# Moving the sample caches to their outputs in the paged sample stage instead of prompt attention

## The chip, the cores and the metric

The kernel runs on one NeuronCore of a Trainium2 chip. The metric is the device time of one execution in microseconds; the median of three runs counts. The engines are TensorE (PE, with its weight loads PEld), VectorE (DVE), ScalarE (ACT), GpSimd (POOL) and SyncE (SP); SP here only issues DMAs. All DMAs of the core run on its 16 DMA engines.

## The reference

One layer of a hybrid decoder, for a prompt of 512 tokens and for 8 sample sequences of 4 new tokens each, that have 2048 past tokens. Mixer A is sparse attention over paged rows (compressed blocks, selected blocks, a window of 512); mixer B is dilated attention with windows of 128, 512 and 2048. A projection goes ahead of them, gates, an output projection, and a mixture of experts follow. Among the outputs are the window caches of the sample sequences, moved on by the new tokens:

```python
win_all = jnp.concatenate([cache_nsa_win[l], jnp.stack([k_w, v_w], axis=2)], axis=1)
win_s.append(win_all[:, -n_w:])
...
buf = jnp.concatenate([dil_caches[g][l], jnp.stack([k, v], axis=2)], axis=1)
dil_s[g].append(buf[:, -n_buf:])
```

So each output cache is the input cache without its first 4 rows, and the 4 new rows behind them. The old rows are plain copies from HBM to HBM: for each sequence 4088 KB (window 2048), 1016 KB (512), 248 KB (128) and 508 KB (window of mixer A). Nothing else in the kernel reads these outputs.

## The kernel before

The program is a sequence of blocks; in a block every engine has its own list of instructions, ordered by semaphores, and the next block begins when all are through. In order of time: loads and norm, the projection (`project`), the finishing of the rows (`finish_rows`), prompt attention in `prompt_nsa` and `prompt_dilated`, then the sample stages `sample_queries`, `sample_dilated`, `sample_nsa`, then `mix`, `route`, `experts`, `finish`. The first blocks of attention are written out step by step; `sample_dilated` and `sample_nsa` are loops of two iterations with four sequences in each.

**The moves.** `move_cache` (L577 to L586) issues one DMA on SP that copies a sequence's old rows and counts on `s_moved`. In `prompt_nsa` SP first loads a table and places small values, then moves the large cache (`cache_dil_w2048`), two sequences for each of the four head pairs (L990 to L993), each pair after the semaphore `s_qt`. In `prompt_dilated` it moves the three smaller caches (L1200 to L1205), four sequences for each of two head pairs, after `s_s`. The last block, `finish`, waits for `s_moved` to reach 16 times 32 (L2801).

**The paged stage, `sample_nsa`.** GpSimd gathers the rows of one sequence from the pages with an indirect DMA (`gather`, L1804 to L1823): 128 partitions of 32 KB into one of two buffers of `sn_raw`, sequence b into buffer b % 2. It counts on `s_raw[b % 2]`. Gathers 0 and 1 of an iteration are issued when the iteration before has used up its rows; gather 2 when sequence 0 is through its transposes, its arranging copies and the copy of values (`s_tp`, `s_arr`, `s_v`; the last is ScalarE's copy at L1921), and gather 3 in the same way after sequence 1. In this text gathers and moves are numbered by sequence, 0 to 7; the second iteration has 4 to 7.

TensorE, for each sequence: transposes of the selected keys from `sn_raw` (L1846) with their scores (L1853), then the compressor, for four parts kg: transposes of the arranged rows (L723), and a hidden product of 16 matmuls for each part (L732), then small products. VectorE, for each sequence: copies of keys and scores, then for each part kg the copy of half of the transposed rows into `sn_xT` (L762) and after it one arranging copy from `sn_raw` (L1947):

```python
def next_arrangement(kg):
    if kg < 2:
        arrange(b, kg + 2)
    elif b < 3:
        arrange(b + 1, kg - 2)
```

So behind the third copy of sequence b stands the first arranging copy of sequence b + 1, which waits for the gather of b + 1; and behind that stands the fourth copy of sequence b, for which TensorE's fourth hidden product of sequence b waits. After the four sequences come the softmax and the value products of all four together. SP has no instructions in this block. `mix` begins with SP's loads of its weights and gates (L2093 and on).

Of the kernel before, what the change touches and what calls it, by code (L numbers as in the profile page):

```python
# [12 lines left out]
TP, BS, SS = 512, 8, 4  # L13
# [117 lines left out]
class Program:  # L131
# [663 lines left out]
    def prompt_nsa(self, rows, qrot, kcT, vc, spare, oT):  # L795
# [8 lines left out]
        PAIRS = NH // 2  # L804
        U = 2 * NT
# [12 lines left out]
        with ExitStack() as s:  # L818
# [20 lines left out]
            s_qt = self.sem("pn_q_transposed")  # L839
# [7 lines left out]
            s_s = self.sem("pn_scores_ready")  # L847
# [9 lines left out]
            with nc.Block() as block:  # L857
# [126 lines left out]
                @block.sync  # L984
                def _(sp):
                    sp.dma_start(self.ks[:, :], self.c["sample"]).then_inc(s_ks, 16)
                    sp.wait_ge(s_z, 1)
                    for i in range(NT):
                        sp.dma_start(vcz[32 * i:32 * i + NC, i, :], vc[:, :]).then_inc(s_vz, 16)
                    for c in range(PAIRS):  # L990
                        sp.wait_ge(s_qt, c + 1)
                        for j in range(BS // PAIRS):
                            self.move_cache(sp, "cache_dil_w2048", "dil2048_sample", BS // PAIRS * c + j)  # L993
                    sp.wait_ge(s_ks, 16)

                @block.gpsimd
# [152 lines left out]
    def prompt_dilated(self, rows, spare, oT):  # L1149
# [7 lines left out]
        PAIRS = DH // 2  # L1157
        U = 3 * NT
# [11 lines left out]
        with ExitStack() as s:  # L1170
# [13 lines left out]
            s_s = self.sem("pd_scores_ready")  # L1184
# [12 lines left out]
            with nc.Block() as block:  # L1197
                @block.sync
                def _(sp):
                    for c in range(PAIRS):  # L1200
                        sp.wait_ge(s_s, U * c + 1)
                        for j in range(BS // PAIRS):
                            for src, dst in (("cache_dil_w512", "dil512_sample"), ("cache_dil_w128", "dil128_sample"),
                                             ("cache_nsa_win", "nsa_win_sample")):
                                self.move_cache(sp, src, dst, BS // PAIRS * c + j)  # L1205
                    sp.wait_ge(self.s_rows_out, 16 * self.n_rows_out)

                @block.gpsimd
# [530 lines left out]
    def sample_nsa(self, oT):  # L1739
# [8 lines left out]
        with ExitStack() as s:  # L1748
# [27 lines left out]
            s_raw = [self.sem(f"sn_raw_loaded{j}") for j in range(2)]  # L1776
# [24 lines left out]
            with nc.Block() as block:  # L1801
                @block.gpsimd
                def _(pool):
# [23 lines left out]
                    with pool.Fori(0, 2) as i:  # L1827
                        gather(i, 0)
                        gather(i, 1)
                        gather(i, 2)  # L1830
                        gather(i, 3)

                @block.tensor
                def _(pe):
# [1217 lines left out]
```

## Time and profile before

| | us |
|---|---|
| median of 3 runs | 1422.72 |
| lowest and highest | 1420.65, 1423.31 |
| the profiled execution | 1413.15 |
| its span on the core | 1411.1 |
| prompt attention (both blocks) | 350 to 543 |
| sample queries and dilated sample attention | 544 to 656 |
| paged stage | 659 to 964 |
| mix, route, experts, finish | 965 to 1411 |

How to read it: times in the rows count from the span's start. In a table by windows, "busy (x)" is the busy time of an engine and its number of instructions in that stretch, PEclk the mean clock that TensorE was granted as a share of full speed, "DMA share" the busy share of the 16 DMA engines. A DMA's issue is short; "to landing" is the time from the issue until all of its data have arrived. A wait is put down to what ended it.

### The profile page before, as it was taken

What the parts mean: (1) busy time and instruction counts of PE and PEld (TensorE: products, weight loads), DVE (VectorE), ACT (ScalarE), POOL (GpSimd) and SP (SyncE); (2) the same over time, 40 slices, a digit from 0 to 9 for tenths busy, and PEclk for the clock granted to TensorE, in tenths of its full rate; (3) what the DMA queues carried; (4) which work ended last, traced back from release to release, by engine and by line L of the source; (5) the groups of instructions that cost most, each with busy time, mean ns of one, the idle gap of its engine ahead of it and who ended that gap; (6) DMA issues with size and microseconds to landing.
All of it is one profiled execution on the core that took longest, in us unless ns stands there. A gap on an engine that the chain in (4) does not pass through costs nothing. (4 is left out here: it accounts for less than half of the span.)

```text
span 1411.1 us, 21060 instructions
## 1 busy us (share of the span) xinstructions
PE 1122.8 (80%) x8362; PEld 823.6 (58%) x8362; DVE 496.1 (35%) x976; ACT 303.6 (22%) x714; POOL 162.0 (11%) x207
## 2 busy tenths in 40 slices
PE   2999997999788898674899589956999299888760
PEld 2999997999455554562678467745745233333220
DVE  6333333242566674432232433342322511100105
ACT  4000002311444562210232213320011011111102
POOL 0600006000233342000000000000000011110100
PEclk9999998999689997776899689977999599999885
DMA  8122222463999483582350503206641969999945
GB/s 242 40 92 98 76 83 39 144 181 110 337 331 317 143 271 120 209 327 87 152 209 31 239 2 135 105 0 227 238 185 41 372 272 425 424 424 423 424 173 194
DMA packets 74639, 280.18 MB, mean 199 GB/s; under 512 B 16772, under 2 KB 45216, under 8 KB 61728
## 3 DMA queue, kind: packets, MB, share of 16 engines
q1 hardware_dynamic: 66144, 231.55, 44.8%
q0 software_dynamic: 5824, 42.48, 7.6%
q10 hardware_dynamic: 2592, 5.05, 1.0%
q8 instruction: 56, 0.92, 0.3%
q14 instruction: 23, 0.19, 0.0%
HBM read 264.80 MB, written 69.53 MB: 237 GB/s over the span
## 5 line engine op out<-in xcount | busy, mean ns | idle before, releaser
L2614 PE MATMUL ex_up_ps<-ex_w_up,ex_hT 128*64 128x512 f32 x512 | 128.6, 660 | 26.1 <-DMA ex_w_up<-in_expert_w_up 25.0
L122 PE MATMUL proj_acc<-w_in_upper,hT_upper 128*128 128x328 f32 x352 | 112.2, 319 | 13.7 <-DVE w_in_rest L116 7.0
L732 PE MATMUL sn_hp<-sn_xT,cmp_w 128*128 128x127 f32 x1024 | 118.3, 275 | 0.0
L732 PEld LDWEIGHTS sn_hp<-sn_xT,cmp_w 128*128 128x128 f32 x1024 | 116.2, 192 | 0.0
L124 PE MATMUL proj_acc<-w_in_upper,hT_rest 128*128 128x328 f32 x352 | 110.9, 315 | 0.0
L2614 PEld LDWEIGHTS ex_up_ps<-ex_w_up,ex_hT 128*64 128x64 f32 x512 | 43.0, 151 | 100.5 <-issue 92.3
L123 PE MATMUL proj_acc<-w_in_rest,hT_upper 128*128 128x328 f32 x252 | 80.1, 318 | 0.0
L122 PE MATMUL merge_ps<-hT_upper,merge_w_upper 128*128 128x272 f32 x256 | 75.8, 296 | 5.1 <-DVE merge_w_rest L116 5.1
L122 PEld LDWEIGHTS proj_acc<-w_in_upper,hT_upper 128*128 128x128 f32 x352 | 67.1, 191 | 15.3 <-issue 14.7
L123 PE MATMUL merge_ps<-hT_rest,merge_w_upper 128*128 128x272 f32 x256 | 74.9, 293 | 0.0
L124 PE MATMUL merge_ps<-hT_upper,merge_w_rest 128*128 128x272 f32 x256 | 74.7, 292 | 0.0
L124 PEld LDWEIGHTS proj_acc<-w_in_upper,hT_rest 128*128 128x128 f32 x352 | 67.0, 190 | 0.0
L2709 DVE TENSOR_TENSOR ex_act<-ex_silu,ex_up_ps 128x256 f32<-128x256 f32 x16 | 6.7, 422 | 156.3 <-ACT ex_silu L2665 156.3
L2635 PE MATMUL ex_down_ps<-ex_w_down,ex_actT 128*64 128x512 f32 x256 | 58.4, 598 | 1.3 <-ACT ex_actT L2675 1.3
L2146 PE MATMUL mx_ps<-mx_w_out,mx_mixT 128*128 128x512 f32 x128 | 56.2, 595 | 1.0 <-DVE mx_products L2237 1.0
L122 PEld LDWEIGHTS merge_ps<-hT_upper,merge_w_upper 128*128 128x128 f32 x256 | 49.4, 193 | 5.5 <-DVE merge_w_rest L116 5.3
L2134 PE MATMUL mx_ps<-oT,mx_w 128*128 128x272 f32 x192 | 45.7, 402 | 8.4 <-DMA mx_w<-in_w_branch_dil 8.4
L123 PEld LDWEIGHTS merge_ps<-hT_rest,merge_w_upper 128*128 128x128 f32 x256 | 49.5, 193 | 0.0
L124 PEld LDWEIGHTS merge_ps<-hT_upper,merge_w_rest 128*128 128x128 f32 x256 | 49.5, 193 | 0.0
L1004 POOL TENSOR_TENSOR qrot_and_spare<-qrot_and_spare,pn_stats 128x256 f32<-128x256 f32 (+3 forms) x32 | 40.1, 1253 | 79.7 <-DVE pn_stats L1071 79.6
L123 PEld LDWEIGHTS proj_acc<-w_in_rest,hT_upper 128*128 128x128 f32 x252 | 48.3, 192 | 0.0
L2134 PEld LDWEIGHTS mx_ps<-oT,mx_w 128*128 128x128 f32 x192 | 37.4, 196 | 16.3 <-DMA mx_w<-in_w_branch_dil 8.5
(439 smaller groups left out, 1890.0 us busy)
## 6 DMA issues: line engine op xcount, KB each, us to landing
ex_w_up<-in_expert_w_up SPq DMA_DIRECT2D x32, 2048.0 KB, 28.2
ex_w_down<-in_expert_w_down SPq DMA_DIRECT2D x32, 1024.0 KB, 30.5
out_dil_sample<-in_cache_dil_w SPq DMA_DIRECT2D x8, 4088.0 KB, 25.5
sd_kv<-in_cache_dil_w SPq DMA_DIRECT2D x16, 1024.0 KB, 12.0
w_in_chunk<-in_w_in SPq DMA_DIRECT2D x11, 1312.0 KB, 5.9
merge_w<-in_w_in SPq DMA_DIRECT2D x16, 512.0 KB, 5.1
out_dil_sample<-in_cache_dil_w SPq DMA_DIRECT2D x8, 1016.0 KB, 10.8
merge_gates_scratch<-qT_dil ACTq DMA_DIRECT2D x16, 272.0 KB, 4.4
```

Source lines behind the costliest of these rows:

```text
L122: pe.matmul(out, a[0], b[0], start=first, stop=False)
L123: pe.matmul(out, a[0], b[1], start=False, stop=False)
L124: return pe.matmul(out, a[1], b[0], start=False, stop=last)
L732: ins = pe.matmul(b["hp"][kg % 2][:, 0:n - 1], self.w1[:, kg // 2, j, :], b["xT"][:, kg % 2, j % 8, j // 8:j // 8 + n - 1], start=j == 0, ...
L1004: pool.tensor_tensor(part, part, bc(st[:, k % 8, 3, :], 2, [P, 2, n]), ALU.mult).then_inc(s_sc, 1)
L2134: ins = pe.matmul(ps[:, 4 * (m % 2) + 2 * p + half, 0:HT], w[:, c0 + k, m * P:(m + 1) * P], oT[:, c0 + k, half * HT:(half + 1) * HT], star ...
L2146: ins = pe.matmul(ps[:, n % 3, :], mixT[:, k, t * P:(t + 1) * P], wo[:, k, half * 512:(half + 1) * 512], start=k == 0, stop=k == KD - 1)
L2614: ins = pe.matmul(up_ps[r, q, :], hT[:, q, c, r], wu[slot][:, u, c, :], start=c == 0, stop=c == KD - 1)
L2635: ins = pe.matmul(dn_ps[r, half, :], aT[:, q, c, r], wd[slot][:, u, c, half * 512:(half + 1) * 512], start=c == 0, stop=c == 1)
L2709: dve.tensor_tensor(ac[:, q, :], sl[:, q, :], up_ps[:, q, FF:2 * FF], ALU.mult).then_inc(s_ac, 1)
```

## The change

In `prompt_nsa` and `prompt_dilated` the moves and the semaphore waits ahead of them are taken out. In `sample_nsa` SP gets a program of its own: a loop of two iterations; in each, for b = 0 to 3, it waits until the rows of sequence 4i + b have landed, with the same count that TensorE and VectorE wait for, and then issues the four moves of that sequence, the large one first. The number of moves, their sizes and the last wait for `s_moved` stay the same; the sequence number in the address comes from the loop's register now. What SP waits for at the ends of the two prompt blocks (`s_ks`, `s_rows_out`) stays.

```diff
@@ prompt_nsa, sync
-                    for c in range(PAIRS):
-                        sp.wait_ge(s_qt, c + 1)
-                        for j in range(BS // PAIRS):
-                            self.move_cache(sp, "cache_dil_w2048", "dil2048_sample", BS // PAIRS * c + j)
                     sp.wait_ge(s_ks, 16)
@@ prompt_dilated, sync
-                    for c in range(PAIRS):
-                        sp.wait_ge(s_s, U * c + 1)
-                        for j in range(BS // PAIRS):
-                            for src, dst in (("cache_dil_w512", "dil512_sample"), ("cache_dil_w128", "dil128_sample"),
-                                             ("cache_nsa_win", "nsa_win_sample")):
-                                self.move_cache(sp, src, dst, BS // PAIRS * c + j)
                     sp.wait_ge(self.s_rows_out, 16 * self.n_rows_out)
@@ sample_nsa
+                @block.sync
+                def _(sp):
+                    MOVED = (("cache_dil_w2048", "dil2048_sample"), ("cache_dil_w512", "dil512_sample"),
+                             ("cache_dil_w128", "dil128_sample"), ("cache_nsa_win", "nsa_win_sample"))
+                    with sp.Fori(0, 2) as i:
+                        for b in range(4):
+                            sp.wait_ge(s_raw[b % 2], 32 * i + 16 * (b // 2) + 16)
+                            for from_cache, to_cache in MOVED:
+                                self.move_cache(sp, from_cache, to_cache, 4 * i + b)
```

## Rows read from the trace of the kernel before

**Rows 1.** The page, busy time (share of the span) and instructions of TensorE.

```profile
PE 1122.8 (80%) x8362; PEld 823.6 (58%) x8362; DVE 496.1 (35%) x976; ACT 303.6 (22%) x714; POOL 162.0 (11%) x207
```

**Rows 2.** Busy time by windows: prompt attention, dilated part, sequences 0 to 3 paged.

```profile
core 0: us, PE busy (x) PEld busy (x) DVE busy (x) ACT busy (x) POOL busy (x), PEclk, DMA share, GB/s
360.00:460.00 100.00, 83.53 (x676) 54.37 (x676) 62.53 (x198) 45.14 (x148) 32.74 (x28) 0.84 0.98 325
480.00:500.00 20.00, 15.15 (x106) 8.54 (x105) 13.31 (x42) 10.84 (x41) 4.80 (x6) 1.00 0.92 300
674.00:786.00 112.00, 104.23 (x776) 85.65 (x776) 34.63 (x59) 33.20 (x54) 2.31 (x5) 0.98 0.27 109
```

**Rows 3.** Longest wait of TensorE from 354 to 457: total us, times, longest.

```profile
PE pn_PT L932 <- DVE pn_pT L1078: 13.8, 8, 3.2
```

**Rows 4.** Timeline, sequences 0 and 1: start, us, instruction, [idle before].

```profile
674.58 1.97 PE L1846 MATMUL sn_tp<-ident,sn_raw 128*128 128x128 f32 x8 [14.19 <-DMA sn_raw<-in_cache_nsa_paged,page_rows]
...
718.43 0.69 DVE L1947 COPY sn_arranged<-sn_raw 128x1024 f32<-128x1024 f32 x1 [1.33 <-DMA sn_raw<-in_cache_nsa_paged,page_rows]
720.92 0.69 DVE L762 COPY sn_xT<-sn_tp 128x512 f32<-128x512 f32 x1 [1.80 <-PE sn_tp L723]
```

**Rows 5.** Timeline of SP: next DMA after the moves; first DMA of mixing.

```profile
543.88 1.98 SPq L1394 DMA_DIRECT2D sd_kv<-in_cache_dil_w  x4
...
965.27 0.38 SPq L2093 DMA_DIRECT2D mx_w<-in_w_branch_nsa  x1
```

**Rows 6.** Groups by shape, 355 to 457: busy us, mean ns, idle before.

```profile
L1004 POOL TENSOR_TENSOR qrot_and_spare<-qrot_and_spare,pn_stats 128x1024 f32<-128x1024 f32 x6 | 11.4, 1893 | 24.1 <-DVE pn_stats L1071 24.1
```

**Rows 7.** The same group from 457 to 480.

```profile
L1004 POOL TENSOR_TENSOR qrot_and_spare<-qrot_and_spare,pn_stats 128x1024 f32<-128x1024 f32 x2 | 3.8, 1894 | 1.1 <-DVE pn_stats L1071 1.0
```

**Rows 8.** SP's queue: packets, MB, engines' share; 353 to 480, 480 to 535.

```profile
q1 hardware_dynamic: 875, 35.53, 83.5%
...
q1 hardware_dynamic: 752, 13.48, 74.2%
```

**Rows 9.** GpSimd's DMA queue, 703 to 722, where gather 2 runs alone.

```profile
q0 software_dynamic: 144, 4.19, 54.9%
```

**Rows 10.** TensorE: third and fourth hidden products of sequences 0, 1, 6.

```profile
693.50 7.31 PE L732 MATMUL sn_hp<-sn_xT,cmp_w 128*128 128x127 f32 x64
...
721.09 7.31 PE L732 MATMUL sn_hp<-sn_xT,cmp_w 128*128 128x127 f32 x64
...
896.60 7.31 PE L732 MATMUL sn_hp<-sn_xT,cmp_w 128*128 128x127 f32 x64
```

**Rows 11.** Landing times of all eight gathers; the longest is gather 1.

```profile
DMA to landing us min/median/max: 13.0/14.0/21.3
```

**Rows 12.** Timeline of GpSimd: issues of gathers 1, 2, 4 and 7.

```profile
662.86 0.97 POOL L1823 DMA_INDIRECT sn_raw<-in_cache_nsa_paged,page_rows  x1 [0.81 <-POOL page_rows L1820]
...
704.16 0.96 POOL L1823 DMA_INDIRECT sn_raw<-in_cache_nsa_paged,page_rows  x1 [0.77 <-POOL page_rows L1820]
...
786.93 0.96 POOL L1823 DMA_INDIRECT sn_raw<-in_cache_nsa_paged,page_rows  x1 [0.77 <-POOL page_rows L1820]
...
879.69 0.96 POOL L1823 DMA_INDIRECT sn_raw<-in_cache_nsa_paged,page_rows  x1 [0.77 <-POOL page_rows L1820]
```

**Rows 13.** Expert row gathers: alone (1129 to 1137), beside weights (1165 to 1190).

```profile
q0 software_dynamic: 144, 0.20, 10.1%
ex_h<-h_scratch,token_table POOLq DMA_INDIRECT x1, 3.3
...
ex_h<-h_scratch,token_table POOLq DMA_INDIRECT x2, 14.4
```

**Rows 14.** Windows of 2 us after the first gather has landed.

```profile
676.00:678.00 2.00, 1.99 (x5) 0.32 (x3) 0.42 (x1) 0.59 (x1) 0.00 (x0) 0.50 1.10 475
678.00:680.00 2.00, 2.00 (x9) 0.75 (x9) 1.28 (x2) 0.08 (x1) 0.00 (x0) 0.99 0.83 360
```

**Rows 15.** Timeline of TensorE at the turn of the paged loop.

```profile
819.57 0.63 PE L1837 MATMUL sn_misc<-sample_place,sn_qT 128*128 128x32 f32 x2 [2.56 <-issue]
```

## The prediction

> **What bounds the kernel now.** I read the page first, then tables of busy time by stretch of the two stages that the diff touches, then waits, then single instructions. TensorE is busy for 80% of the span [rows 1], but the stages differ, so each is read alone. In the four head-pair turns of prompt attention the DMA engines are full (share 0.98 over 100 us) with the moves of the 2048-row cache, and TensorE is busy 83.5 us of the 100 at a mean granted clock of 0.84; in the first 20 us of the dilated part the moves fill 0.92 and the clock stands at 1.00; while sequences 0 to 3 are worked on in the paged stage TensorE is busy 104 of 112 us and the DMA engines are idle for three quarters [rows 2]. So the change takes work from a stretch where transfers are full and puts it where they are free, on average. The question is what waits for a transfer in either place.
>
> In prompt attention nothing does: while the moves run, the longest wait of TensorE is for a VectorE copy [rows 3], and the list of waits of that stretch has no entry that a DMA ended, on any engine. The paged stage hangs on transfers: TensorE and VectorE sat 14 us until the first gather had landed [rows 4], and the next gathers land just ahead of their use. All later stages follow this one, and its last instruction is followed at once by loads for the mixing stage on SP's queue [rows 5]: a microsecond lost here is lost at the end.
>
> **What is removed from prompt attention, and its worth.** 32 issues on SP (8 of 4088 KB, 24 smaller) and their traffic. SP has nothing behind them: its next DMA after them belongs to the block of the sample queries and is issued when that begins, at 543.9 [rows 5]. So the issues are worth nothing. The traffic could slow the engines; it doesn't by the rows: GpSimd's multiply of 128x1024 takes 1893 ns with the moves on and 1894 with them off [rows 6, 7], and the other shapes of that table agree as closely. Worth taken: 0. The bound on the gain is the half-clock time: 0.16 of 83.5 us is 13.4 us, if the moves held the clock down; I leave it out of the sum because the clock is 1.00 at a DMA share of 0.92 [rows 2].
>
> **What is added to the paged stage.** SP waits there for the pages of sequence b (4.19 MB in `sn_raw`) and then issues four moves of sequence b. Nothing else is queued on SP in that block, so the added waits and issues hold up nobody; the load falls on the 16 DMA engines, which the gathers of GpSimd's queue share.
>
> Size: the large moves filled 83.5% of 127 us for 35.5 MB, of which the eight moves are 33.5 MB: 106 x 33.5/35.5 / 8 = 12.5 us of all engines for one. The 24 smaller ones took 74.2% of 55 us, 5.1 us for each sequence [rows 8]. So one sequence's moves cost 17.6 us of all 16 engines, a gather 54.9% of 19 us = 10.4 us [rows 9], together 28.0 us; a sequence takes TensorE 27.6 us (693.50 to 721.09) [rows 10]. The engines would be just over full as long as sequences follow each other, and each set of moves starts when a gather has landed and the next are still to come.
>
> Slack: where a gather is late, VectorE stands at the arranging copy of the next sequence (L1947), and behind that in its queue is the copy of transposed halves (L762) that TensorE's fourth hidden product of the current sequence needs. These copies take 0.69 us each [rows 4], 1.4 together; the fourth product begins halfway through the 7.31 us pieces, at 697.2, 724.7 and 27.6 us after that, 752.3 [rows 10]. So gathers 1, 2, 3 must land by 695.8, 723.3 and 750.9. Now they land at 662.9 + 21.3 = 684.2, 704.2 + 14.0 = 718.2 and 704.2 + 27.6 + 14.0 = 745.8 [rows 11, 12]: slacks of 11.6, 5.1 and 5.1 us.
>
> How the engines divide themselves between a gather and moves no row shows for these sizes, so I bound it. **If the two share time equally**: gather 1, with some 6.5 us of engine time left at 674.5, lands 6.5 us later (690.7): no stall. The moves then have 11.1 + 17.6 us left, up to 719.4; gather 2 takes 10.4 us longer and lands at 728.6, 5.3 us too late. By then 1.2 us of older moves are left, so moves 2 run up to 747.4; gather 3, issued at 737.1, meets 10.3 us of them and lands at 737.1 + 14.0 + 10.3 = 761.4 against 756.2, 5.2 more. Sum 10.5 us. **If all moves issued earlier go first**: gather 1 lands 17.6 us later, at 701.8, 6.0 too late. Moves 1 run up to 719.4; gather 2, issued at 710.2, waits for 9.2 us of them: 733.4 against 729.3, 4.1 more. Gather 3, issued at 741.9, waits for 9.1 us of moves 2: 765.0 against 761.0, 4.0 more. Sum 14.1 us. **If gathers go first**: 0.
>
> The nearest rows are the row gathers of the expert stage: alone one lands 3.3 us after its issue, beside the stream of weights after 14.4, though its 144 packets bring 0.20 MB [rows 13]. So GpSimd's queue does not go first. 11 us for the 9 packets of an engine (144/16) is 1.2 us each; a move's packet (35.53 MB / 875 = 40.6 KB) is larger than those of the weights. I take 13 us, nearer the second end. The Trainium skill's "DMA: Bandwidth & Descriptors", section "Queues, rings and completion order", says that an engine goes round its queues packet by packet; with about as many move packets as gather packets in line, nearly all the moves would pass before the gather ends, and the sum would be near the upper end. The expert rows agree in direction and are rather worse than one for one.
>
> In the second loop iteration (sequences 4 to 7) the same arithmetic gives nothing: gather 4 is issued when sequence 3 and its softmax are under way (786.9, 13 us later then), after moves 3 have ended (765 + 17.6 = 783). Gather 5 is late by at most 17.6 us, against a need at 896.6 - 55.2 + 2.3 = 843.7 where it now lands near 810. Gather 6 (27.6 us before gather 7, 852.1) finds the moves of 4 and 5 done by about 842. Moves 6 run from 866.1 to 883.7, so gather 7, issued at 879.7, lands by 897.7 against a need at 898.9 [rows 10 to 12]. The last moves end near 915, 50 us before the mixing stage's loads.
>
> Two small terms. After a wait TensorE comes back slowly: the granted clock was still 0.50 some 2 us after the first gather had landed and 0.99 in the next 2 us [rows 14]. Three stalls of 4 to 6 us may each cost about half of 3.6 us; lateness before the last stall gives the moves more time and comes back there, so I add 1 us (0 to 5). And at the loop's turn TensorE waits 2.56 us for nothing but its own program [rows 15]; with moves 4 in flight that supply would share the DMA engines, 0 to 2.6 more, taken as 1 us.
>
> **Sum.** 13 + 1 + 1 - 0 = 15 us. The profiled execution took 1413.15 us (span 1411.1), 9.6 below the median of 1422.72; the stage does not depend on where that difference comes from. 1413 becomes 1428 profiled, and 1422.7 becomes about 1437.5.
>
> **The rivals.** *Gathers keep their pace*, because packets of the looped moves are smaller or the engines favour GpSimd's queue: then moves slip into the gaps and nothing stalls, 1422 to 1426, say 1423. Against it stand the expert rows; it decides where a gather lands less than 5.1 us late. *Prompt attention speeds up*: the moves, not the order of its steps, would hold the clock down there. Price up to 13.4 us; it ends on the faster side where the gain is above the stalls, say half the stalls against all of that gain: 1422.7 - 13.4 + 7 = 1416. For it speaks 0.84 against 1.00, against it the equal durations and the clock of 1.00 beside full moves. *A backlog that never drains*: one sequence's moves take clearly more than 17.6 us when issued with an address from the loop's register, then gather 4 and the mixing loads queue behind them; at 25 us each, 8 x 7.4 = 59 us more transfer, of which the gaps (75% of the stage idle now) take up two thirds: another 20 us, 1457.
>
> The Trainium skill's "TensorE: Matmul & The Clock Gate", section "HAM oscillation — how this bites in real kernels", says that waits for DMA between bursts of matmuls throw the clock back to half each time. By that rule each stall would cost about 2 us more and the sum would be 19 us, 1442. [rows 14] agree after a wait of 14 us; no row shows it for one of 4 us.
>
> **How the numbers follow.** Forecast 0.70; gathers keep pace 0.14; prompt attention speeds up 0.07; backlog 0.09. An execution is told from no change beyond 0.2% (2.8 us). Forecast and backlog are slower, except 0.03 of the forecast that ends inside 2.8 us: slower 0.76, same 0.17, faster 0.07. The range reaches from the gathers' rival (1423) to both upper ends, 14.1 + 5 + 2.6 = 22 us and a little more: 1447; outside it lie the backlog and the faster rival.
>
> **What would show it.** In prompt attention: the same length between head-pair turns, DMA idle. In the paged stage: DMA full from 674 to about 785, gathers 1 to 3 with 20 us and more to landing instead of 14, new waits of TensorE for the copy of L762, sequences 0 to 2 longer by 3 to 6 us each, 4 to 7 not. It is wrong if landings stay near 14 us, or if TensorE's clock in prompt attention rises to 1.00.

## The result

The changed kernel takes 1430.64 us (median) against 1421.06 us for the kernel before, measured side by side: a ratio of 1.0078 with a 95% interval of 1.0050 to 1.0106, that is 7 to 15 us slower, 11 in the middle. 1437.5 had been forecast, from 1422.7. Single executions of the kernel before lie between 1411.99 and 1424.14 us, so a difference of a few us shows in the ratio over many executions and not in one of them.

Four stretches, from the timelines of one execution of each kernel (1413.15 us before, 1428.95 us after; us):

| stretch | before | after |
|---|---|---|
| start to the first instruction of prompt attention | 349.8 | 357.1 |
| prompt attention and dilated samples, up to the issue of gather 0 | 310.8 | 308.5 |
| issue of gather 0 to the first load of mixing | 304.6 | 316.0 |
| from there to the end | 445.8 | 445.4 |

The first line lies ahead of everything that the diff touches. It differs between executions of one kernel as well (357.1 and 352.2 us in two traces of the changed kernel; 349.8 to 360.1 over all traces of this study), so it is no part of the change. That the profiled execution came out at 1428.95 us, where 1428 had been forecast, is therefore luck. The change's own cost stands in the third line, +11.4 us, the same as the ratio gives. The second is 2.3 us shorter, which two executions can't tell from nothing; an experiment below settles it.

The page of the changed kernel, TensorE's busy time (as [rows 1]) and the DMA engines' busy share in 40 slices:

```profile
PE 1126.9 (79%) x8360; PEld 828.4 (58%) x8362; DVE 495.7 (35%) x976; ACT 303.8 (21%) x714; POOL 162.2 (11%) x207
DMA  8122222453100002583988595814750969999945
```

TensorE does the same work. The DMA engines are now idle in slices 12 to 15, prompt attention, and busy in 20 to 22 (tenths 9, 8, 8), sequences 0 to 3 of the paged stage.

Busy time by windows of the changed kernel, as [rows 2]; the second begins, as there, at the landing of gather 0 (679.5 us here, 674.5 before), the third 1.5 us after TensorE's first new wait:

```profile
core 0: us, PE busy (x) PEld busy (x) DVE busy (x) ACT busy (x) POOL busy (x), PEclk, DMA share, GB/s
367.00:467.00 100.00, 83.68 (x688) 54.72 (x688) 63.81 (x203) 46.16 (x152) 33.42 (x28) 0.85 0.00 1
679.00:791.00 112.00, 99.55 (x714) 80.79 (x715) 34.06 (x57) 30.47 (x50) 2.29 (x4) 0.96 0.88 322
736.00:740.00 4.00, 3.97 (x24) 3.78 (x23) 0.00 (x0) 0.00 (x0) 0.00 (x0) 0.66 0.73 262
```

In prompt attention the DMA share fell from 0.98 to 0.00, and neither TensorE's busy time (83.53 before, 83.68 now) nor its granted clock (0.84, 0.85) moved. GpSimd's multiply, as [rows 6], by shape:

```profile
L1000 POOL TENSOR_TENSOR qrot_and_spare<-qrot_and_spare,pn_stats 128x1024 f32<-128x1024 f32 x6 | 11.4, 1894 | 24.4 <-DVE pn_stats L1067 24.4
```

1893 ns with the moves beside it, 1894 without. In the first 112 us of the paged stage's work the DMA engines went from 0.27 to 0.88 busy, and TensorE was busy for 5 us less of its 104.

The gathers of the changed kernel, landing times as [rows 11]:

```profile
DMA to landing us min/median/max: 13.0/20.0/33.3
```

The timeline of the changed kernel: gathers 2 and 3 are issued, SP starts a sequence's moves when its gather has landed (so that these issues follow the landings), VectorE and TensorE wait; at the bottom TensorE's turn of the loop, as [rows 15].

```profile
698.98 7.37 PE L732 MATMUL sn_hp<-sn_xT,cmp_w 128*128 128x127 f32 x64
...
701.24 2.07 SPq L584 DMA_DIRECT2D out_dil_sample<-in_cache_dil_w  x3
...
709.71 0.96 POOL L1813 DMA_INDIRECT sn_raw<-in_cache_nsa_paged,page_rows  x1 [0.77 <-POOL page_rows L1810]
...
733.09 0.69 DVE L1947 COPY sn_arranged<-sn_raw 128x1024 f32<-128x1024 f32 x1 [10.45 <-DMA sn_raw<-in_cache_nsa_paged,page_rows]
733.31 2.29 SPq L584 DMA_DIRECT2D out_dil_sample<-in_cache_dil_w  x3
...
734.51 5.46 PE L732 MATMUL sn_hp<-sn_xT,cmp_w 128*128 128x127 f32 x32 [4.15 <-DVE sn_xT L762]
...
743.33 0.96 POOL L1813 DMA_INDIRECT sn_raw<-in_cache_nsa_paged,page_rows  x1 [0.77 <-POOL page_rows L1810]
...
764.23 0.69 DVE L1947 COPY sn_arranged<-sn_raw 128x1024 f32<-128x1024 f32 x1 [7.97 <-DMA sn_raw<-in_cache_nsa_paged,page_rows]
...
765.65 3.83 PE L732 MATMUL sn_hp<-sn_xT,cmp_w 128*128 128x127 f32 x32 [1.68 <-DVE sn_xT L762]
...
834.00 0.63 PE L1837 MATMUL sn_misc<-sample_place,sn_qT 128*128 128x32 f32 x2 [4.43 <-issue]
...
840.63 0.37 PE L1846 MATMUL sn_tp<-ident,sn_raw 128*128 128x128 f32 x1 [0.86 <-issue]
```

Gather 1 lands 33.3 us after its issue (21.3 before) and TensorE just doesn't stand: its third and fourth products run as one piece at 698.98, as in [rows 10]. Up to VectorE's start gather 2 takes 23.4 us, gather 3 20.9; the piece splits, and the fourth product waits 4.15 and 1.68 us for the copy of L762. After the first of these waits it takes 5.46 us instead of 3.74: the clock in that window is 0.66. At the turn of the loop TensorE stands 4.43 and then 0.86 us for nothing that the trace names, 2.56 before.

How the DMA engines divide themselves between a gather (GpSimd's queue, q0) and moves (SP's queue, q1) the queues' rows show: packets, MB, engines' share. First 684 to 696, gather 1 beside the large move of sequence 0; then 718 to 730, gather 2 beside the end of the moves of sequence 1, the small caches above all:

```profile
q1 hardware_dynamic: 52, 3.40, 69.1%
q0 software_dynamic: 48, 1.51, 31.7%
...
q0 software_dynamic: 96, 3.15, 61.9%
q1 hardware_dynamic: 96, 1.81, 35.5%
```

In both stretches about as many packets of the one queue pass as of the other, 48 against 52 and 96 against 96, so the queues get one packet each in turn. The shares of time follow from the packets' sizes: 3.40 MB / 52 = 65 KB beside 31 KB left the gather a third of the engines, 19 KB beside 33 KB more than half. And gather 2 also begins late: its first packet starts 6.1 us after its issue, 1.7 in the kernel before.

So the 11.4 us of the stage are made of 5.8 us of waits for late gathers, 2.1 us of lower clock behind them (the intervals from gather 2 to 3 and 3 to 4 grew by 6.0 and 1.9 us, together 7.9), 2.7 us at the turn, and 0.8 us that I can't place.

### The profile page after: what moved, and what is told of

Its sections match the earlier page's. It is cut to its first block and busy times, and to the rows that moved or that the text cites. A ratio compares the mean times of both kernels' runs of the same rounds, so it can differ in the third digit from the quotient of the medians.

```text
span 1426.9 us, 21165 instructions
## 1 busy us (share of the span) xinstructions
PE 1126.9 (79%) x8360; PEld 828.4 (58%) x8362; DVE 495.7 (35%) x976; ACT 303.8 (21%) x714; POOL 162.2 (11%) x207
## 5 line engine op out<-in xcount | busy, mean ns | idle before, releaser
L2614 PE MATMUL ex_up_ps<-ex_w_up,ex_hT 128*64 128x512 f32 x512 | 126.5, 651 | 27.6 <-DMA ex_w_up<-in_expert_w_up 26.1
L122 PE MATMUL merge_ps<-hT_upper,merge_w_upper 128*128 128x272 f32 x256 | 78.9, 308 | 5.1 <-DVE merge_w_rest L116 5.1
L122 PEld LDWEIGHTS merge_ps<-hT_upper,merge_w_upper 128*128 128x128 f32 x256 | 52.3, 204 | 5.5 <-DVE merge_w_rest L116 5.3
L123 PEld LDWEIGHTS merge_ps<-hT_rest,merge_w_upper 128*128 128x128 f32 x256 | 52.4, 205 | 0.0
```

Of the source, the lines that this page charges most:

```text
L122: pe.matmul(out, a[0], b[0], start=first, stop=False)
L123: pe.matmul(out, a[0], b[1], start=False, stop=False)
L2614: ins = pe.matmul(up_ps[r, q, :], hT[:, q, c, r], wu[slot][:, u, c, :], start=c == 0, stop=c == KD - 1)
```

## The experiments

My theory: what the change costs is gathers that come late because moves are under way beside them, and something at the loop's turn; prompt attention gives nothing back. Rivals: prompt attention does get faster and hides a larger loss; the moved bytes slow the paged stage wherever they lie in it; the order of code and the loop on SP cost the time.

An overview first. From the timeline of one execution of each kernel: the time between the issues of gathers 2 and 3 and of 3 and 4 (27.6 and 55.2 where nothing stalls), of 5 and 6 (the loop's turn lies in it) and TensorE's wait at the turn. The ratio is that to the kernel before, with its 95% interval, over more executions; the kernels were timed in four sets, each with the kernel before beside them.

| kernel | ratio | 2 to 3 | 3 to 4 | 5 to 6 | wait at the turn |
|---|---|---|---|---|---|
| before | 1 | 27.59 | 55.18 | 63.24 | 2.56 |
| changed | 1.0078 (1.0050 to 1.0106) | 33.62 | 57.10 | 65.47 | 4.43 + 0.86 |
| e1_none | 1.0011 (0.9986 to 1.0036) | 27.59 | 55.17 | 61.21 | 2.36 |
| e2_late | 1.0039 (1.0004 to 1.0073) | 27.58 | 55.18 | 68.18 | 9.05 + 1.5 |
| e3_two | 1.0217 (1.0181 to 1.0252) | 37.22 | 68.13 | 65.42 | 6.76 + 1.1 |
| e4_4k | 1.0100 (1.0068 to 1.0132) | 29.14 | 55.18 | 61.51 | 2.81 |
| e5_clear_turn | 0.9991 (0.9970 to 1.0012) | 27.59 | 55.18 | 63.65 | 2.72 |
| e6_first_half | 1.0038 (1.0014 to 1.0062) | 33.65 | 57.07 | 61.57 | 1.97, for VectorE |
| e7_second_half | 1.0041 (1.0020 to 1.0063) | 27.59 | 55.18 | 63.59 | 5.97 |
| e8_large_only | 1.0019 (0.9998 to 1.0041) | 27.59 | 55.18 | 64.92 | 6.07 |
| e9_turn_only | 1.0150 (1.0115 to 1.0185) | 37.87 | 57.55 | 61.17 | 2.59 |
| e10_after_again | 1.0119 (1.0080 to 1.0158) | 33.57 | 56.80 | 72.63 | 7.97 + 3.48 |

The column "5 to 6" also carries the clock: the 128 products of L1890 in it took 5.43 us in the trace of before and 3.70 in that of the changed kernel. Differences of 2 us there mean little; the wait beside it means more.

**Without the moves (e1_none).** Their traffic is left out altogether.

```diff
-                    with sp.Fori(0, 2) as i:
-                        for b in range(4):
-                            sp.wait_ge(s_raw[b % 2], 32 * i + 16 * (b // 2) + 16)
-                            for from_cache, to_cache in MOVED:
-                                self.move_cache(sp, from_cache, to_cache, 4 * i + b)
+                    sp.wait_ge(s_raw[0], 16)
```

> The changed kernel with no moves anywhere: the old rows of the four sample caches are left out of the outputs, the new rows are written as before. What it asks: is prompt attention faster without the moves, and is the paged stage as long as in the kernel before once no move lies in it? My theory: prompt attention gains nothing, and all that the change costs comes from late gathers; so 1421 us (1418 to 1424), gathers 1, 2, 3 landing again about 21, 14 and 14 us after their issues, TensorE without a wait for the copy of transposed halves. Rival, prompt attention held down by the moves: up to 13 us faster, 1408 to 1415, and the changed kernel would then hide a loss of 20 us and more in the paged stage. Rival, something other than the moves costs the 10 us (the order of code, the loop on SP): 1428 to 1432.

Measured: 1419.77 us, ratio 1.0011 (2 us faster to 5 us slower). Windows of prompt attention and of the first four sequences (gather 0 lands at 677.3 here), and the gathers' landings:

```profile
362.00:462.00 100.00, 83.96 (x687) 54.75 (x687) 63.89 (x203) 46.53 (x153) 33.64 (x29) 0.85 0.00 1
677.00:789.00 112.00, 104.67 (x774) 85.80 (x774) 34.57 (x59) 32.81 (x53) 2.29 (x4) 0.98 0.27 109
```

```profile
DMA to landing us min/median/max: 12.9/14.1/21.2
```

Prompt attention without moves is not faster: from its first instruction to the issue of gather 0 this kernel takes 312.0 us, the kernel before 310.8. The paged stage without moves is that of before. The rival of a faster prompt attention falls, as its bound of 13.4 us is 2 us at most by the interval. What the change costs comes with the moves or with SP's loop that issues them, which this kernel leaves out as well; e5_clear_turn below has both and tells them apart.

**The same moves one gather later (e2_late).**

```diff
-                            sp.wait_ge(s_raw[b % 2], 32 * i + 16 * (b // 2) + 16)
+                            if b < 3:
+                                sp.wait_ge(s_raw[(b + 1) % 2], 32 * i + 16 * ((b + 1) // 2) + 16)
```

> The changed kernel, but the moves of sequence b wait for the gather of sequence b+1 (those of the last sequence of an iteration follow at once behind those of the third). The same bytes in the same stage, begun one gather later. My theory, that only a gather which is outstanding while moves run comes late: gather 1 lands alone (684); the moves begun there take 17.6 us and are done near 702, before gather 2 is issued at 704; gather 2 lands after 14 us; of the next moves about 4 us are left when gather 3 is issued, which lands 2 to 4 us late against a slack of 5. No stall, 1421 to 1424 us. Rival, that 6 MB of moves for each sequence slow the stage wherever in it they lie (the engines' own accesses, or more transfers than the stage has room for): as the changed kernel, 1430 to 1433.

Measured: 1425.77 us, ratio 1.0039 (1 to 10 us). Gather 2 lands 14.1 us after its issue as forecast, gather 3 after 18.7, a little later than I had said but inside its slack: both intervals of the first iteration are those of before, and TensorE has no wait for the copy of L762. But 5.5 us remain, and the timeline shows where:

```profile
821.37 2.12 SPq L584 DMA_DIRECT2D out_dil_sample<-in_cache_dil_w  x3
...
824.52 1.06 PE L1899 MATMUL sn_hp<-sample_place,sn_o_masked 128*128 128x16 f32 x8 [2.24 <-DVE sn_o_masked L2010]
834.63 0.63 PE L1838 MATMUL sn_misc<-sample_place,sn_qT 128*128 128x32 f32 x2 [9.05 <-issue]
```

SP begins the moves of sequence 4 at 821.4; TensorE finishes the first iteration at 825.6 and stands 9.05 us before the first product of the second. So the loss of the first kind is gone, and one of a second kind, which I had taken as 1 us, is larger than in the changed kernel. The expectation of no loss was wrong for that reason.

**Two sequences behind each gather (e3_two).**

```diff
-                    with sp.Fori(0, 2) as i:
-                        for b in range(4):
-                            sp.wait_ge(s_raw[b % 2], 32 * i + 16 * (b // 2) + 16)
-                            for from_cache, to_cache in MOVED:
-                                self.move_cache(sp, from_cache, to_cache, 4 * i + b)
+                    for b in range(4):
+                        sp.wait_ge(s_raw[b % 2], 16 * (b // 2) + 16)
+                        for j in (2 * b, 2 * b + 1):
+                            for from_cache, to_cache in MOVED:
+                                self.move_cache(sp, from_cache, to_cache, j)
```

> The changed kernel with the moves of two sequences behind each of gathers 0 to 3 and none in the second iteration: twice the load beside the gathers that came late. It tells apart how a gather and moves divide the DMA engines. If they share the time equally, a gather beside moves takes at most 10.4 us more, however many moves are queued: landings near 33, 24 and 24 us, stalls of 0 to 2, 5 and 5 us, perhaps 5 more for gather 6, since the moves last until about 865; 1434 to 1440 us. If moves issued earlier go first, each gather waits for up to 35 us of them: stalls of some 23, 19 and 19 us, 1475 to 1490 us. The changed kernel itself, with 33.3, 23.5 and 21.0 us, speaks for the first.

Measured: 1448.39 us, ratio 1.0217 (26 to 36 us). Timeline, issues of gathers 2 and 3 and VectorE's start after them:

```profile
703.85 0.97 POOL L1813 DMA_INDIRECT sn_raw<-in_cache_nsa_paged,page_rows  x1 [0.77 <-POOL page_rows L1810]
...
730.02 0.69 DVE L1947 COPY sn_arranged<-sn_raw 128x1024 f32<-128x1024 f32 x1 [13.24 <-DMA sn_raw<-in_cache_nsa_paged,page_rows]
741.07 0.96 POOL L1813 DMA_INDIRECT sn_raw<-in_cache_nsa_paged,page_rows  x1 [0.77 <-POOL page_rows L1810]
770.15 0.69 DVE L1947 COPY sn_arranged<-sn_raw 128x1024 f32<-128x1024 f32 x1 [16.16 <-DMA sn_raw<-in_cache_nsa_paged,page_rows]
```

26.2 and 29.1 us: far from the 49 that 35 us of moves going first would give (14 + 35), a little over the 24.4 of an equal share. By the queues' rows gather 2 had 39.7% of the engines from its issue to its landing and the moves 62.0% (144 packets and 180), gather 3 36.5% and the moves 63.2% (144 and 215). So moves queued earlier do not pass as a block; the engines are divided, in the moves' favour. The total was above my 13 to 18 us: TensorE waited 16.8 us for the two gathers, since with the slack of 5 us used up every further us is its own; at the turn of the loop it stood 5.3 us longer than before; and the intervals of the table hold 6 us more behind the stalls.

**Moves in packets of 4 KB (e4_4k).**

```diff
         flat = "b w c h d -> b (w c h d)"
+        if src.shape[1] == 2048:
+            half = "b (x two y) -> (b x) two y"
+            for h in range(2):
+                sp.dma_start(dst.rearrange(flat)[bass.ds(b, 1), 0:n].rearrange(half, two=2, y=2 * row)[:, h],
+                             src.rearrange(flat)[bass.ds(b, 1), SS * row:w * row].rearrange(half, two=2, y=2 * row)[:, h]
+                             ).then_inc(self.s_moved, 16)
+            return
         sp.dma_start(
```

> The changed kernel, but each move of the 2048-row cache is issued as two moves of alternating 4 KB pieces (pairs of rows), so that its packets are 4 KB and not some 60 KB; bytes, places and order are the same. If the DMA engines took a gather's and the moves' packets in turn, one for one, the gather's 32 KB packets would lose little to packets of 4 KB: landings near 22, 15 and 15 us, no stall, 1421 to 1424 us. If they divide the time between the two queues whatever the packets, landings and time stay as in the changed kernel, 1430 to 1433 us. If 4 KB pieces take clearly longer for the same bytes, the moves' own landings grow beyond 17 us and the backlog reaches the second iteration: 1440 and more. My guess is between the first two, 1426.

Measured: 1432.68 us, ratio 1.0100 (10 to 19 us). Timeline: gather 2's issue and landing, SP at the moves of sequences 1 and 2, TensorE's only wait of this kind and its start on mixing:

```profile
701.55 32.07 SPq L591 DMA_DIRECT2D out_dil_sample<-in_cache_dil_w  x2
...
703.17 0.96 POOL L1820 DMA_INDIRECT sn_raw<-in_cache_nsa_paged,page_rows  x1 [0.77 <-POOL page_rows L1817]
...
723.69 0.69 DVE L1954 COPY sn_arranged<-sn_raw 128x1024 f32<-128x1024 f32 x1 [7.58 <-DMA sn_raw<-in_cache_nsa_paged,page_rows]
725.12 3.83 PE L739 MATMUL sn_hp<-sn_xT,cmp_w 128*128 128x127 f32 x32 [1.28 <-DVE sn_xT L769]
...
982.54 27.78 PE L2141 MATMUL mx_ps<-oT,mx_w 128*128 128x272 f32 x109 [20.00 <-DMA mx_w<-in_w_branch_dil]
```

The same start in the kernel before:

```profile
972.09 28.28 PE L2134 MATMUL mx_ps<-oT,mx_w 128*128 128x272 f32 x116 [8.39 <-DMA mx_w<-in_w_branch_dil]
```

Two of my three cases came true in part, and the total fell into the range of the remaining one for another reason than that case had. The gathers come through earlier: 20.5 us for gather 2 and 18.9 for gather 3 instead of 23.4 and 20.9, one stall of 1.28 us, the whole paged stage 304.4 us as before. But the bytes move more slowly (262 GB/s in the 112 us from the landing of gather 0, 322 in the changed kernel), SP itself stands up to 32 us in two issues, and the backlog reaches the mixing stage, for whose weights TensorE waits 11.6 us longer than in the kernel before. From its first load to the end this kernel takes 459.5 us instead of 445.8. This is the rival of a backlog that never drains, with another cause than the one I gave it. The Trainium skill's "DMA: Bandwidth & Descriptors", "Queues, rings and completion order", has an engine take its queues in turn by packets; these rows agree in direction, as gathers gain when the moves' packets get smaller, but 32 KB against 4 KB still left gather 2 6.5 us late. The packets of the changed kernel, 48 against 52 and 96 against 96, agree with it in number. Here the engines weren't even full while gather 2 was outstanding (52.1% gather, 22.6% moves), so turns by packet don't explain all of its lateness, and since SP also issued the moves more slowly, the run doesn't separate smaller packets from fewer bytes beside the gather.

**One gather later, and a clear turn of the loop (e5_clear_turn).** e2_late with one wait more:

```diff
+                            if b == 0:
+                                sp.wait_ge(s_S[3], 4 * i + 1 + CREDIT)
```

> The kernel with the moves one gather later, and one wait more: the first moves of each iteration also wait until TensorE has scored the fourth quarter of that iteration's first sequence, so that none are issued just ahead of TensorE's turn of the loop. In the kernel with the later moves TensorE stood 9.1 us at that turn for nothing that the trace names (2.4 us without moves), with four moves issued 4 us ahead of it; the gathers there cost next to nothing. If that wait is TensorE's own instructions coming late behind moves, it falls to 2.4 to 2.6 us and the kernel takes as long as the one without moves, 1419 to 1422 us. If it belongs to something else in the stage (the gathers of the second iteration, the older moves), it stays and the time is 1425 to 1427 us.

Measured: 1419.0 us, ratio 0.9991 (4 us faster to 2 slower). TensorE at the turn:

```profile
829.32 0.63 PE L1840 MATMUL sn_misc<-sample_place,sn_qT 128*128 128x32 f32 x2 [2.72 <-issue]
```

All 48 MB are moved in the paged stage, by the loop on SP, and it costs nothing. That takes away the rivals of the bytes and of SP's loop, and shows the two places where moves do cost: beside a gather that they make later than its slack (gathers 3 and 7 land after 18.8 and 19.3 us here, still inside it), and just ahead of TensorE's turn.

The second wait is TensorE's instructions arriving late. DMA queues around the turn of e1_none (816 to 823) and of e10_after_again (826 to 837), packets, MB, share of the engines:

```profile
q8 instruction: 2, 0.03, 2.0%
```

```profile
q1 hardware_dynamic: 133, 3.58, 94.5%
...
q8 instruction: 1, 0.02, 0.6%
```

Without moves two packets of the instruction queue pass in 7 us; with moves filling the engines one passes in 11 us. The queue's rows don't say for which engine, but the times of the packets do. In all twelve traces one of them ends 1.3 to 1.6 us before TensorE's first product of the second iteration. Where no large move is queued, that packet starts no later than 0.2 us after the end of the first iteration's last product (817.09 after 817.01 in the kernel before, 826.70 after 826.59 here). Behind queued large moves it starts 1.9 to 6.4 us after it, and TensorE's wait is longer by about as much:

| kernel | last product ends | packet starts, ends | first product | wait |
|---|---|---|---|---|
| before | 817.01 | 817.09, 818.05 | 819.57 | 2.56 |
| changed | 829.57 | 831.50, 832.46 | 834.00 | 4.43 |
| e10_after_again | 828.48 | 833.77, 834.90 | 836.45 | 7.97 |
| e2_late | 825.58 | 831.95, 833.10 | 834.63 | 9.05 |
| e4_4k | 815.49 | 815.58, 816.78 | 818.30 | 2.81 |

In e4_4k moves are under way at the turn too (the engines 0.47 busy in that wait), with the large cache in packets of 4 KB, and the packet isn't late.

**The halves (e6_first_half, e7_second_half).** One half of the sequences is moved in the paged stage at the change's places, the other in prompt attention as before. The first half (the second one has 32 and 4 for the two zeros, and the other sequences in prompt attention):

```diff
+                    for b in range(4):
+                        sp.wait_ge(s_raw[b % 2], 0 + 16 * (b // 2) + 16)
+                        for from_cache, to_cache in MOVED:
+                            self.move_cache(sp, from_cache, to_cache, 0 + b)
```

> The changed kernel with only sequences 0 to 3 moved in the paged stage, at its places there; those of sequences 4 to 7 stay in the two stages of prompt attention, as in the kernel before. By the trace of the changed kernel the late gathers of the first iteration cost 4.2 and 1.7 us of waits and about 2 us of lower clock behind them, and the wait at the turn of the loop 1.9 us that the moves of sequence 4 bring. So here 8 us: 1428 to 1430, and 2.4 to 2.6 us at the turn of the loop. If late gathers do not add to the end (given back later), 1421 to 1423.

> The other half: sequences 4 to 7 are moved in the paged stage, 0 to 3 in the two stages of prompt attention. I expect no TensorE wait for a late gather, 4 to 5 us instead of 2.4 at the turn of the loop, and in all 2 to 4 us: 1422 to 1425. If the cost went with the bytes moved in the stage it would be half of what the change costs, 1426, in this and in the other half alike.

Measured: 1425.7 us, 1.0038 (2 to 9 us), and 1426.2 us, 1.0041 (3 to 9 us); 5.4 and 5.8 us, which add up to the 11.1 of the whole change in its first measurement. TensorE's waits for the copy in the first half (total, times, longest), and its turn in the second:

```profile
PE sn_hp L732 <- DVE sn_xT L762: 5.8, 2, 4.2
```

```profile
828.29 0.63 PE L1848 MATMUL sn_misc<-sample_place,sn_qT 128*128 128x32 f32 x2 [5.97 <-issue]
```

The first half has the stalls and no wait of that kind at the turn; the second has the turn and no stall above 0.4 us. Equal halves are also what a cost by bytes would give, but e5_clear_turn excludes that. The first half came out lower than the 8 us of its two intervals (inside the interval), the second higher than my 2 to 4; its trace is from one of its quickest executions and shows 3.4 us at the turn.

**Only the large cache (e8_large_only).** The three smaller ones stay in prompt attention.

```diff
-                    MOVED = (("cache_dil_w2048", "dil2048_sample"), ("cache_dil_w512", "dil512_sample"),
-                             ("cache_dil_w128", "dil128_sample"), ("cache_nsa_win", "nsa_win_sample"))
+                    MOVED = (("cache_dil_w2048", "dil2048_sample"),)
```

> The changed kernel with only the 2048-row cache moved in the paged stage; the three smaller ones stay in the dilated part of prompt attention. A sequence's moves are then 12.5 us of all DMA engines instead of 17.6, with a gather 22.9 of the 27.6 us that a sequence takes TensorE. If a gather beside moves gets half of the engines' time, as the changed kernel's landings say: gather 1 lands near 33 us after its issue as before, 2 near 18 and 3 near 15 us, stalls of 0 to 2 us in all; with 2 to 4 us at the turn of the loop 1423 to 1426. If it is the beginning of moves, not their length, that makes a gather late, 1429 to 1431.

Measured: 1422.54 us, ratio 1.0019 (0 to 6 us slower). No stall in the first iteration, 6.07 us at the turn:

```profile
828.49 0.63 PE L1843 MATMUL sn_misc<-sample_place,sn_qT 128*128 128x32 f32 x2 [6.07 <-issue]
```

The landings are near the 18 and 15 us that I expected: gather 2 lands after 16.7 us and gather 3 after 15.4. Their moves are not done when they are issued (the large moves of sequences 1 and 2 end at 716.1 and 742.6, these gathers are issued at 710.65 and 738.24), but little is left of them, and the delay of 2.1 to 2.4 us stays inside the slack. It is the length of the moves against the gap, not their beginning.

**The turn alone (e9_turn_only), and the changed kernel again (e10_after_again).** The added wait of e5_clear_turn, in the changed kernel.

> The changed kernel with the one wait more: the first moves of each iteration also wait until TensorE has scored the fourth quarter of that iteration's first sequence; the moves of the other sequences start where the changed kernel starts them. It leaves the late gathers 2 and 3 as they are and takes away only what the moves cost at the turn of the loop. My account of the change, by the runs so far: about 8 us for the late gathers with the lower clock behind them, 2 to 4 us for the turn. So 1427 to 1429 us, TensorE's wait at the turn 2.4 to 2.8 us, gather 2 still 22 us and more to landing, and 2 to 4 us less than the changed kernel beside it. In the first iteration the added wait also delays the moves of sequence 0 by some 7 us, which lets gather 1 land earlier but leaves the later gathers as late. If the turn costs nothing in the changed kernel, both take the same.

> The changed kernel itself, beside the one above on the same chip: 1429 to 1432 us; late gathers 2 and 3 with TensorE waits near 4 and 2 us, and a wait of 4 to 6 us at the turn of the loop. It tells how far the single profile read so far is typical.

Measured: 1440.33 us, 1.0150 (16 to 26 us), and 1437.22 us, 1.0119 (11 to 22 us). Timeline of e9_turn_only:

```profile
689.93 2.41 SPq L584 DMA_DIRECT2D out_dil_sample<-in_cache_dil_w  x3
693.39 2.07 SPq L584 DMA_DIRECT2D out_dil_sample<-in_cache_dil_w  x3
...
740.45 5.58 PE L732 MATMUL sn_hp<-sn_xT,cmp_w 128*128 128x127 f32 x32 [8.28 <-DVE sn_xT L762]
...
837.43 0.63 PE L1839 MATMUL sn_misc<-sample_place,sn_qT 128*128 128x32 f32 x2 [2.59 <-issue]
...
898.88 6.53 PE L732 MATMUL sn_hp<-sn_xT,cmp_w 128*128 128x127 f32 x32 [8.09 <-DVE sn_xT L762]
```

The turn went down to 2.59 us as said, yet the kernel got no faster than the changed one beside it (1437.22 us): my expectation forgot that the next gather, alone now, lands early. Gather 1 lands at 691.5, while SP has just begun the delayed moves of sequence 0, and gather 5 while SP still stands at the added wait; so two sequences' moves (35 us) start together, and gathers 2 and 6 meet both. Gather 2 now stalls TensorE 8.28 us, and the second iteration, free in the changed kernel, 8.09. The wait has to come together with the later start, as in e5_clear_turn.

The changed kernel again, timeline at the turn:

```profile
836.45 0.63 PE L1837 MATMUL sn_misc<-sample_place,sn_qT 128*128 128x32 f32 x2 [7.97 <-issue]
...
845.69 0.37 PE L1846 MATMUL sn_tp<-ident,sn_raw 128*128 128x128 f32 x1 [3.48 <-issue]
```

The first iteration repeats to 0.3 us (33.57 and 56.80); the turn took 11.4 us instead of 5.3. So the price of the turn differs by several us between two traces of one kernel, taken in different sets; the packet of instructions starts 1.9 us after the first iteration's end in the one and 5.3 in the other. With 8.9 us over the 2.56 of before, in place of 2.7, and 7.6 us in the two intervals, the sum is 16.5 us; the ratio of this set gives 17.

## Why the prediction was right, and where it was not

The direction and the range (1423 to 1447) held; the point was 4 us high on the difference, 15 against 11. That it came so near is in part luck, as terms were wrong in opposite ways: the stalls 7 us too high, the turn and the clock together 3 us too low.

- *Prompt attention, 0.* Right: ratio 1.0011 without any moves, with equal busy time and clock beside full and beside empty DMA engines. The reading that a clock of 1.00 under full moves in [rows 2] excludes the moves as the cause stood.
- *Sizes and slacks.* Right. Gather 2 landed 9.4 us late against a slack of 5.1 and stalled TensorE 4.15; gather 3 6.9 late and 1.68; gather 1 12.0 late against 11.6 and nothing. The place was also right: L1947, then L762, then the fourth product. One reading was off: of gather 1 not some 6.5 us of engine time was left when gather 0 had landed, but 7.8 (80.5% of the engines from 674.5 to 684.2 in the kernel before).
- *The share, 13 us of stalls.* The mis-sized term. Of my two ends, 10.5 and 14.1, I took a value near the second because of the expert stage's row gathers [rows 13]; the measured waits are 5.8 us. Neither end is how the engines divide themselves: they take a packet of each queue in turn. For gather 1, a third of the engines beside 65 KB packets, this meant 12.0 us, just its slack, where the second end had a stall of 6.0. For gathers 2 and 3 the two ends differ little, since the moves that they met (10.0 and 8.1 us of all engines by the queues' rows) were through before they landed. The equal share gave 5.3 and 5.2 for them: the first is near, the second too large, as the 2 us of lost clock put gather 3 off, while the moves went on. I had named that return and left it out of the sum. That a block of moves does not go first e3_two shows, with 26.2 and 29.1 us in place of 49. [rows 13] were the wrong neighbour: there a gather of 0.20 MB in small packets ran beside a stream of weights; here packets of 32 KB ran beside moves in packets of up to 65 KB. That packets take turns was right; that the sum would then be near the upper end did not follow, as gather 1 had slack for what it lost.
- *The second iteration, 0 for stalls.* Right in the changed kernel (27.59 us from gather 6 to 7, one wait of 0.15 us behind gather 7); it holds only while moves start one sequence at a time, as e9_turn_only shows.
- *Clock, 1 us.* Measured 2.1, inside 0 to 5: nearly all of it behind the 4.15 us wait (5.46 us instead of 3.74, at a granted clock of 0.50 from 735.5 to 738.5, 1.2 GHz, the lower of its two levels), next to none behind the one of 1.68 (3.83 at a clock of 1.00). The Trainium skill's "TensorE: Matmul & The Clock Gate", "HAM oscillation — how this bites in real kernels", tells of waits for DMA that throw the clock back one after the other, and I had priced that at 2 us for each stall. The runs agree for waits of 4 and 8 us (products of 5.46, 5.58 and 6.53 us behind them) and show nothing of it for those of 1.28 to 2.11 us, behind which a product took 3.83.
- *The turn of the loop, 1 us, bound 2.6.* The other mis-sized term; its mechanism, instructions that share the DMA engines with the moves, was right. I bounded it by doubling the wait of [rows 15]. The waits over the 2.56 of before were 2.7 and 8.9 us in the two traces of the changed kernel, 3.4 in e7_second_half and 8.0 in e2_late, where the moves start 4 us ahead of the turn. The row showed a wait with idle DMA engines and said nothing of one behind queued moves; an honest upper bound would have been the time of the moves in line, up to 17.6 us.
- *The rivals.* Gathers that keep pace and a faster prompt attention did not happen. The backlog happened only with 4 KB packets.

What stays open: why the turn's price differs so between two traces of one kernel; why a packet of instructions waits for up to 6.4 us behind large moves, longer than one packet in turn would take (a packet of 65 KB took 2.4 to 3.3 us); why the first packet of gathers 2 and 3 comes 4 to 5 us later beside moves; and whether the changed kernel's cost really lies nearer 11 or 17 us, since the two sets' intervals (1.0050 to 1.0106, 1.0080 to 1.0158) overlap. None of the kernels tried is faster than the one before: with nothing to win in prompt attention, the best place in the paged stage only comes out even.

## What to carry to other kernels

In this kernel full DMA engines cost nothing where nothing waits for a transfer, and idle ones were not free room where everything waits for the next one: ask what is outstanding when a transfer starts. A bulk move beside a transfer on the critical path took packet for packet with it until the move was done, so that packets of 65 KB left a third of the engines to packets of 32 KB; start it when no awaited one is outstanding, keep it shorter than the gap to the next issue, don't let a wait bunch two of them, and don't start one just ahead of an engine's turn of a loop. Here moves one gather later, with one wait more at the turn, took the cost from 11 us to nothing.

## What the runs showed of the hardware

- TensorE's turn of a loop, 2.4 to 2.7 us on idle DMA engines, took 4.4 to 9.1 us (and a second wait of up to 3.5 us) when large moves had been queued shortly before. A packet of the instruction queue ended 1.3 to 1.6 us before TensorE went on in all twelve traces; behind large moves it started 1.9 to 6.4 us late.
- The 16 DMA engines took packets of a gather and of moves in turn, not first come first served: 48 against 52 and 96 against 96. By time the gather had 0.32 of them beside packets of 65 KB, 0.62 beside packets of 19 KB, and 0.37 to 0.40 up to its landing with up to 35 us of moves in line.
- The same bytes in packets of 4 KB: gather 2 3 us earlier, but 262 instead of 322 GB/s in 112 us, and two issues that took SP 32 us.
- TensorE's waits of 1.3 to 2.1 us in the middle of its work left the granted clock at 1.00; those of 4.2, 8.1 and 8.3 us were followed by 0.50 and cost 1.7 to 2.8 us in the product behind them.
